# Earlier release of a PSUM pair in the convolution stages, and transposes over two banks, in a hybrid decoder layer

## The chip, the cores and the metric

The kernel runs on all 8 cores of one Trainium2 chip, each core on its own share of the tokens, with no exchange between them. The metric is the time on the device of the slowest core, in microseconds. Two dies hold cores 0 to 3 and 4 to 7.

## What is computed

One decoder layer with two parts, on new sequences (4 of 2048 tokens) and on 128 running ones (8 tokens each, with state). The change lies in the causal depthwise convolution of the first part's x, B and C columns:

```python
h = rms_norm(x, p["norm_mix_pre"])
proj = h @ p["w_in"]                      # gMLP u, v | SSD z | SSD x,B,C | dt
...
xbc, new_conv = causal_depthwise_conv(xbc, conv_state, conv_w, conv_b)   # 4 taps
xbc = jax.nn.silu(xbc)
...
y, new_state = ssd_scan(xs, dt, a, bm, cm, ssm_state)                    # Mamba-2, chunks of 128
y = y * silu(z); y = group_rms_norm(y) * norm_w
mix = concat([gate_out, y]) @ p["w_out"];  x = x + rms_norm(mix)
f = conv_ffn(rms_norm(x));                 x = x + rms_norm(f)
```

`new_conv` holds the last 3 rows of the convolution's input, for the new sequences and for each running one; both are outputs.

## The kernel before, in words

Each core works through 16 stages in a fixed order (`STAGES`): n1, L1, L2, xA, zA, sA, gA, wA, xB, zB, sB, gB, wB, up, dA, dB. A and B are the two groups of token columns of a core (A 512 and B 640, the latter with 128 columns of running sequences); L1 and L2 are "light" passes over 512 columns each that only build the state which comes into A. Each engine has a program of its own, written out in order by hand (`pe_...`, `act_...`, `dve_...`, `pool_...`), and engines meet in semaphores: an event is recorded with `ev`, and `of` gives the count to wait for. `mm` counts TensorE's large products, `sx` its small ones, `de` and `dq` VectorE's events, `aq` and `ae` ScalarE's, `po` GpSimd's.

**The x stages** (L1, L2, xA, xB) run over blocks of 128 channels, one block a unit: 20 units in L1 and L2, 24 in xA and xB. For a unit u

- TensorE (`pe_xunit`, line 491) multiplies 16 blocks of weights into 1 bank (L1) or 2 banks (the others, 32 matmuls) of PSUM banks 0 to 3. `pe_pair` gives out the banks in turn, so with two banks a unit has to wait until the unit before the last has given its pair back, by the event `tap` of VectorE.
- ScalarE (`act_tap0`) reads the pair twice, into `cacc` (line 1178, the newest tap with the bias) and `caccb` (1183 or 1185, the next tap). In xB four small copies follow: the running sequences' 128 columns into `xh` (1194), their old 3 rows beside them (1195), the last three prompt rows into `hist_s` (1196) and the new 3 rows into `sconv` (1198), which waits for the copy of line 1195. Then comes the event `tap0`.
- VectorE (`dve_taps`) waits for `tap0` and adds the other two taps of the prompt columns, from PSUM (line 1655, twice); in xB three dependent taps of the running columns follow, from `xh` in SBUF (line 1663). After the last one comes the event `tap`.
- GpSimd (`pool_conv`, line 2287) waits for `tap` and adds `caccb` to `cacc`; ScalarE (`act_silu`) applies SiLU to the sum, one unit later.

xB also carries the end of group A's first part, one column block f of 16 at a time: VectorE scales `mo` (line 2056, units 5 to 20), GpSimd adds the residual (`pool_x1`, line 2333, units 5 to 20), ScalarE squares it (`act_sqx`, line 1472, units 6 to 21) and GpSimd adds up the squares (`pool_accx`, line 2041, units 8 to 22). VectorE also makes `csT` from PSUM in units 5, 7, 9, 11 and 13. GpSimd issues the weights' transfers at every odd unit (line 2277, four slots).

**The light stages** have more: after SiLU TensorE transposes the unit (`pe_lite_T`, line 540) into PSUM bank 6, VectorE evacuates that (`dve_evT`, lines 1673, 1681 and 1683, event `evT`), and TensorE multiplies the outcome into the chunk states in bank 7 (`pe_lite_St`, lines 556 and 559). On TensorE each unit u is followed by the transposes of unit u−2 and the states of unit u−3. Bank 5 takes the dt product (`pe_dt`, line 442) at the start of each x stage and the decay sums, which ScalarE has read with the event `etot`. The last transposes of L1 and L2 (units 18 and 19) lie in the next stage (`pe_lite_tail`).

The wait that gives out the pair, and what ends a unit on VectorE:

```python
r0 = pe_pair(pe, runs[0][1], len(runs) == 2, de, "tap", g, c)     # pe_xunit
v.wait_ge(aq.h, aq.of("tap0", g, c))                              # dve_taps
o = v.scalar_tensor_tensor(out, src, w(3 - d), out, MUL, ADD)     # d = 2, 3: line 1655
o = v.scalar_tensor_tensor(a3, xh[u % 2][:, :, 3 - d:11 - d], w(3 - d), a3, MUL, ADD)   # line 1663
o.then_inc(de.h, de.ev("tap", g, c))
```

Of the kernel before, what the change touches and what calls it, by code (L numbers as in the profile page):

```python
# [104 lines left out]
def emit(nc, tables, strict):  # L105
# [252 lines left out]
    def bf(ap):  # L358
        return ap.bitcast(BF16)
# [125 lines left out]
    def pe_xunit(pe, g, u, half, W):  # L485
        c = ORD[g][u]
        runs = XCH[g][0]
        r0 = pe_pair(pe, runs[0][1], len(runs) == 2, de, "tap", g, c)
        for c0, n in runs:
            for k in range(16):  # L490
                o = pe.matmul(psf[:, r0:r0 + n], W[:, (half * 16 + k) * 128:(half * 16 + k + 1) * 128], H[g][:, k, c0:c0 + n],  # L491
                              start=(k == 0), stop=(k == 15))
            r0 += n
        o.then_inc(mm.h, mm.ev("x", g, c))

    def pe_xhalf(pe, u, half, W, second):

        g = "L1"
        c = ORD[g][u]
        if not second:  # L500
            r0 = pe_pair(pe, 512, False, de, "tap", g, c)
        else:
            r0 = region["tap", g, c]
        c0 = 256 if second else 0
        for k in range(16):
            if second and k % 4 == 0:
                pe.wait_ge(dq.h, dq.of("hTq", k // 4))
            o = pe.matmul(psf[:, r0 + c0:r0 + c0 + 256], W[:, (half * 16 + k) * 128:(half * 16 + k + 1) * 128],
                          H[g][:, k, c0:c0 + 256], start=(k == 0), stop=(k == 15))
        if second:  # L510
            o.then_inc(mm.h, mm.ev("x", g, c))
# [3 lines left out]
    def pe_first(pe):  # L515
# [11 lines left out]
            pe_xhalf(pe, u, u, early[0], True)  # L527
        wfree[0] = mm.n

    def pe_lite_T(pe, g, u):  # L530
        c = ORD[g][u]
        pe.wait_ge(aq.h, aq.of("silu", g, c))
        if u >= 1:
            pe.wait_ge(de.h, de.of("evT", g, ORD[g][u - 1]))
        elif g == "L2":
            pe.wait_ge(de.h, de.of("evT", "L1", ORD[g][19]))
        src = xsl[u % 3]
        dst = bf(ps[:, 6, 0:256])
# [630 lines left out]
    def act_tap0(a, g, u):  # L1169
# [4 lines left out]
        if u >= 3:  # L1174
            a.wait_ge(aq.h, aq.of("silu", g, ORD[g][u - 3]))
        a.wait_ge(mm.h, mm.of("x", g, c))
        r = region["tap", g, c] + lead
        a.activation(cacc[u % 3][:, 0:w], psf[:, r:r + w], AF.Identity, bias=scw[:, c, 4:5], scale=scw[:, c, 3:4])  # L1178
        if u >= 2:
            a.wait_ge(po.h, po.of("conv", g, ORD[g][u - 2]))  # L1180
# [5 lines left out]
        if s:  # L1186
            x3 = psf[:, r + npr:r + npr + 128].rearrange("p (j t) -> p j t", t=8)
            hs = sconv[:, c, :].rearrange("p (j k) -> p j k", k=3)
            h = xh[u % 2]
            if u == 0:  # L1190
                a.wait_ge(aux_in.h, aux_in.of("sconv"))
            if u >= 2:
                a.wait_ge(de.h, de.of("tap", g, ORD[g][u - 2]))
            a.copy(h[:, :, 3:11], x3)
            a.copy(h[:, :, 0:3], hs).then_inc(aq.h, aq.ev())
            a.copy(hist_s[:, c, :], psf[:, r + npr - 3:r + npr])
            a.wait_ge(aq.h, aq.n)
            o = a.copy(hs, x3[:, :, 5:8])
        o.then_inc(aq.h, aq.ev("tap0", g, c))

    def act_silu(a, g, u):
# [440 lines left out]
    def dve_taps(v, g, u):  # L1642
# [1 line left out]
        ac = cacc[u % 3]  # L1644
        w = lambda kk: scw[:, c, kk:kk + 1]
        runs, lead, npr, s = XCH[g]
        bk = psf[:, region["tap", g, c]:region["tap", g, c] + lead + npr + (128 if s else 0)]
        v.wait_ge(aq.h, aq.of("tap0", g, c))
        for d in (2, 3):
            t = ac if d == 2 else caccb[g][u % 2]  # L1650
# [2 lines left out]
            else:  # L1653
                out, src = t[:, d:npr], bk[:, 0:npr - d]
            o = v.scalar_tensor_tensor(out, src, w(3 - d), out, MUL, ADD)  # L1655
        if not s:
            o.then_inc(de.h, de.ev("tap", g, c))
            return
        a3 = ac[:, npr:npr + 128].rearrange("p (j t) -> p j t", t=8)
        for d in (1, 2, 3):  # L1660
            if d > 1:
# [1183 lines left out]
```

## Time and profile before

| what | value |
|---|---|
| time, median of 3 runs | 2492.08 us (2491.72 to 2493.51) |
| the profiled execution | 2493.6 us; its span on core 7, the slowest, 2492.1 us |
| spans of the cores | 2465.2 (core 5) to 2492.1 us |
| TensorE busy | 2294.8 us (92% of the span), mean granted clock 0.973 |
| VectorE, ScalarE, GpSimd busy | 1366.3 (55%), 868.9 (35%), 676.8 us (27%) |
| chain that ended last, by engine | TensorE 70%, VectorE 11%, DMA 7%, issue 5%, ScalarE 4% |
| L1, L2, xA | some 50 to 336 us of the span |
| xB, then zB | 752.9 to 884.6 us, then to 985 us |

All profiles here are of core 7. The stages' limits differ, so what counts for a change is the stage that it touches: which wait ends last there. Times of the timelines are us from the span's start; an operation on VectorE or ScalarE may start some 0.1 us before the one ahead of it has ended.

### The profile page before, as it was taken

What the parts mean: (1) busy time and instruction counts of PE and PEld (TensorE: products, weight loads), DVE (VectorE), ACT (ScalarE), POOL (GpSimd) and SP (SyncE); (2) the same over time, 40 slices, a digit from 0 to 9 for tenths busy, and PEclk for the clock granted to TensorE, in tenths of its full rate; (3) what the DMA queues carried; (4) which work ended last, traced back from release to release, by engine and by line L of the source; (5) the groups of instructions that cost most, each with busy time, mean ns of one, the idle gap of its engine ahead of it and who ended that gap; (6) DMA issues with size and microseconds to landing.
All of it is one profiled execution on the core that took longest, in us unless ns stands there. A gap on an engine that the chain in (4) does not pass through costs nothing.

```text
span 2492.1 us, 44740 instructions; the slowest of 8 cores (2465.2 to 2492.1 us)
## 1 busy us (share of the span) xinstructions
PE 2294.8 (92%) x15985; PEld 1483.0 (60%) x15985; DVE 1366.3 (55%) x2733; ACT 868.9 (35%) x1592; POOL 676.8 (27%) x753
## 2 busy tenths in 40 slices
PE   5888998889998898887999999999999999999994
PEld 4467886558445565545767545555555666446763
DVE  4668534774235734875421496888888885000113
ACT  3665643542226533553121343333333332111111
POOL 1336522550002823551100140222221210010223
PEclk8999999999999999998989999999999999999997
DMA  9785788935996975855659899766655895987996
GB/s 218 129 169 106 129 164 130 123 90 136 189 157 128 193 138 96 128 128 186 171 104 182 167 194 187 158 159 161 161 140 123 188 185 119 176 153 131 174 197 159
DMA packets 83338, 381.55 MB, mean 153 GB/s; under 512 B 9904, under 2 KB 18352, under 8 KB 58032
## 3 DMA queue, kind: packets, MB, share of 16 engines
q0 software_dynamic: 43952, 283.27, 63.8%
q1 hardware_dynamic: 34560, 78.63, 10.9%
q10 hardware_dynamic: 4608, 16.78, 1.8%
q8 instruction: 132, 2.16, 0.4%
q14 instruction: 86, 0.70, 0.1%
HBM read 576.88 MB, written 59.85 MB: 256 GB/s over the span
## 4 chain that ended last, share of the span: by engine, by line
PE 70%; DVE 11%; DMA 7%; issue 5%; ACT 4%; POOL 1%; DVEq 0%; SPq 0%; ACTq 0%; POOLq 0%
PE psum L978 23%; PE psum L922 10%; PE psum L1001 9%; PE psum L491 6%; PE psum L860 5%; PE psum L623 5%; PE psum L683 4%; DMA t_x1r<-x_A 2%; DMA t_wslot<-w_down 2%; DVE t_caccb L1655 1%; DMA x_B<-t_mo 1%; DVE t_cacc L1663 1%; PE psum L1021 1%; DVE t_mix L1885 1%; DVE t_fa L2100 1%
## 5 line engine op out<-in xcount | busy, mean ns | idle before, releaser
L978 PE MATMUL psum<-t_h,t_wslot 128*128 128x324 bf16 (+2 forms) x4224 | 695.8, 326 | 3.4 <-DVE t_fa L2111 2.7
L978 PEld LDWEIGHTS psum<-t_h,t_wslot 128*128 128x128 bf16 x4224 | 409.9, 97 | 288.8 <-issue 4.5
L1001 PE MATMUL psum<-t_actT,t_wslot 128*128 128x321 bf16 (+1 forms) x1936 | 323.8, 329 | 8.0 <-DMA t_wslot<-w_down 6.3
L1496 ACT ACTIVATE t_fa<-psum,t_cpk 128x510 f32<-128x510 f32 (+2 forms) x264 | 175.5, 671 | 416.8 <-PE psum L978 285.2
L1001 PEld LDWEIGHTS psum<-t_actT,t_wslot 128*128 128x128 bf16 x1936 | 188.3, 97 | 143.9 <-issue 12.7
L922 PE MATMUL psum<-t_mix,t_wslot 128*128 128x321 bf16 (+1 forms) x1536 | 258.3, 331 | 5.1 <-ACT t_accw L1445 3.1
L922 PEld LDWEIGHTS psum<-t_mix,t_wslot 128*128 128x128 bf16 x1536 | 151.5, 99 | 110.3 <-issue 7.7
L2167 DVE TENSOR_TENSOR t_accf<-t_accf,t_sqf 128x510 f32<-128x510 f32 (+2 forms) x32 | 23.7, 741 | 325.7 <-ACT t_sqf L1524 325.7
L2100 DVE SCALAR_TENSOR_TENSOR t_fa<-psum,t_cpk,t_fa 128x510 f32<-128x510 f32 (+2 forms) x264 | 150.3, 569 | 75.2 <-ACT t_fa L1496 74.0
L2287 POOL TENSOR_TENSOR t_cacc<-t_cacc,t_caccb 128x512 f32<-128x512 f32 (+2 forms) x88 | 117.0, 1331 | 221.0 <-DVE t_caccb L1655 120.8
L2111 DVE SCALAR_TENSOR_TENSOR t_fa<-psum,t_cpk,t_fa 128x510 f32<-128x510 f32 (+2 forms) x264 | 150.3, 569 | 19.0 <-DVE t_fa L2100 0.9
L2277 POOL DMA_DIRECT2D t_wslot<-w_up x62 | 34.8, 561 | 426.0 <-PE psum L978 385.0
L1655 DVE SCALAR_TENSOR_TENSOR t_cacc<-psum,t_cpk,t_cacc 128x512 f32<-128x512 f32 (+2 forms) x88 | 65.8, 747 | 126.1 <-ACT t_caccb L1183 67.7
L1520 ACT COPY t_fo<-psum 128x321 f32<-128x321 f32 (+1 forms) x48 | 23.0, 480 | 319.2 <-PE psum L1001 290.5
L491 PE MATMUL psum<-t_hL,t_wslot 128*128 128x258 bf16 (+2 forms) x896 | 133.7, 307 | 0.0
L491 PE MATMUL psum<-t_hB,t_wslot 128*128 128x322 bf16 (+1 forms) x768 | 108.8, 300 | 16.3 <-DVE t_cacc L1663 16.3
L2277 POOL DMA_DIRECT2D t_wslot<-w_down x64 | 34.1, 533 | 284.3 <-PE psum L1001 230.7
L1178 ACT ACTIVATE t_cacc<-psum,t_cpk 128x512 f32<-128x512 f32 (+2 forms) x88 | 70.9, 805 | 108.2 <-PE psum L491 99.5
L491 PEld LDWEIGHTS psum<-t_hL,t_wslot 128*128 128x128 bf16 x896 | 86.8, 99 | 35.4
L491 PEld LDWEIGHTS psum<-t_hB,t_wslot 128*128 128x128 bf16 x768 | 73.3, 97 | 52.3 <-issue 22.9
L2030 DVE TENSOR_TENSOR t_accw<-t_accw,t_sqw 128x512 f32<-128x512 f32 (+1 forms) x30 | 22.8, 760 | 127.4 <-ACT t_sqw L1445 127.3
L491 PE MATMUL psum<-t_hA,t_wslot 128*128 128x259 bf16 (+1 forms) x768 | 87.6, 275 | 1.7 <-DVE t_caccb L1655 1.6
(315 smaller groups left out, 3626.5 us busy)
## 6 DMA issues: line engine op xcount, KB each, us to landing
t_wslot<-w_up POOLq DMA_DIRECT2D x62, 1024.0 KB, 11.3
t_wslot<-w_in POOLq DMA_DIRECT2D x60, 1024.0 KB, 10.1
t_wslot<-w_down POOLq DMA_DIRECT2D x64, 704.0 KB, 8.6
t_wslot<-w_out POOLq DMA_DIRECT2D x32, 1024.0 KB, 11.5
t_wslot<-w_v POOLq DMA_DIRECT2D x16, 1024.0 KB, 10.0
t_wslot<-w_ub POOLq DMA_DIRECT2D x16, 1024.0 KB, 6.1
t_sj<-sstT POOLq DMA_DIRECT2D x32, 512.0 KB, 10.6
o_sst_s<-t_sj ACTq DMA_DIRECT2D x32, 512.0 KB, 6.5
```

The lines of the kernel that those rows point to most:

```text
L491: o = pe.matmul(psf[:, r0:r0 + n], W[:, (half * 16 + k) * 128:(half * 16 + k + 1) * 128], H[g][:, k, c0:c0 + n], start=(k == 0), stop=(k = ...
L623: o = pe.matmul(bk[:, 0:n], W[:, kk * 128:(kk + 1) * 128], H[g][:, k, c0:c0 + n], start=(k == 0), stop=(k == 15))
L683: o = pe.matmul(bk, h[:, k, c0:c0 + 128], W[:, (k % 8) * 512:(k % 8 + 1) * 512], start=(k == 0), stop=(k == 15))
L860: o = pe.matmul(bk[:, 0:n], W[:, kk * 128:(kk + 1) * 128], H[g][:, k, c0:c0 + n], start=(k == 0), stop=(k == 15))
L922: o = pe.matmul(bk[:, 0:n], W[:, k * 128:(k + 1) * 128], mix[g][:, k, c0:c0 + n], start=(i == 0), stop=(i == 31))
L978: o = pe.matmul(bk[:, 0:n], W[:, kk * 128:(kk + 1) * 128], h[:, k, c0:c0 + n], start=(k == 0), stop=(k == 15))
L1001: o = pe.matmul(bk[ck][:, 0:n], W[:, k * 128:(k + 1) * 128], actT[g][:, kk, c0:c0 + n], start=(kk == 0), stop=(kk == 43))
L1496: a.activation(fa[q][z][:, o0:o0 + w], pb("fconv", g, c, z, ck)[:, 2:2 + w], AF.Identity, bias=fcw[:, ch, 3:4], scale=fcw[:, ch, 2:3]).the ...
L1655: o = v.scalar_tensor_tensor(out, src, w(3 - d), out, MUL, ADD)
L2100: v.scalar_tensor_tensor(out, bk[:, 1:1 + npr], w(1), out, MUL, ADD).then_inc(dq.h, dq.ev())
L2111: o = v.scalar_tensor_tensor(out, bk[:, 0:npr], w(0), out, MUL, ADD)
L2287: pl.tensor_tensor(cacc[u % 3][:, o:npr], cacc[u % 3][:, o:npr], caccb[g][u % 2][:, o:npr], ADD).then_inc(po.h, po.ev("conv", g, c))
```

## The change

It has four parts.

1. VectorE gets a new event `read` behind its second tap from PSUM, and the pair goes back to TensorE on that event instead of `tap`. In L1, L2 and xA the two are the same instruction; in xB `read` comes ahead of the three taps of line 1663. With it TensorE gets two further waits for `tap0` in xB and at the first two column blocks of zB.
2. In xB ScalarE makes the two copies that read PSUM first (`hist_s`, then `xh`), gives `tap0` there, and makes the other two behind it; the new 3 rows are now copied from `xh`. They have an event of their own, `hist`, for which VectorE waits ahead of line 1663.
3. In L1 and L2 the transposes of the odd units 5 to 17 go to bank 5 (`T_bank`), the others to bank 6. The transposes of units 6 to 18 wait for the evacuation of the unit before the last instead of the last, and those of unit 5 for `etot`.
4. As bank 5 is the dt product's too, `pe_dt` at L2 and at xA waits for the evacuation of unit 17 of the stage before.

```diff
@@ pe_dt
         pe.wait_ge(dq.h, dq.of("hT", g, 1))
+        if g in ("L2", "A"):
+            pe.wait_ge(de.h, de.of("evT", BEHIND[g], ORD["L1"][17]))
@@ pe_xunit
-        r0 = pe_pair(pe, runs[0][1], len(runs) == 2, de, "tap", g, c)
+        if XCH[g][3] and u >= 2:
+            pe.wait_ge(aq.h, aq.of("tap0", g, ORD[g][u - 2]))
+        r0 = pe_pair(pe, runs[0][1], len(runs) == 2, de, "read", g, c)
@@ pe_lite_T
+    def T_bank(u):
+        return 5 if u % 2 and 5 <= u <= 17 else 6
+
...
-        if u >= 1:
+        if u == 5:
+            pe.wait_ge(aq.h, aq.of("etot", g))
+        elif 6 <= u <= 18:
+            pe.wait_ge(de.h, de.of("evT", g, ORD[g][u - 2]))
+        elif u >= 1:
             pe.wait_ge(de.h, de.of("evT", g, ORD[g][u - 1]))
...
-        dst = bf(ps[:, 6, 0:256])
+        dst = bf(ps[:, T_bank(u), 0:256])
@@ pe_z
+                if g == "B" and c < 2 and ck == 0:
+                    pe.wait_ge(aq.h, aq.of("tap0", g, ORD[g][22 + c]))
@@ act_tap0
-            a.copy(h[:, :, 3:11], x3)
+            a.copy(hist_s[:, c, :], psf[:, r + npr - 3:r + npr])
+            a.copy(h[:, :, 3:11], x3).then_inc(aq.h, aq.ev("tap0", g, c))
             a.copy(h[:, :, 0:3], hs).then_inc(aq.h, aq.ev())
-            a.copy(hist_s[:, c, :], psf[:, r + npr - 3:r + npr])
             a.wait_ge(aq.h, aq.n)
-            o = a.copy(hs, x3[:, :, 5:8])
+            a.copy(hs, h[:, :, 8:11]).then_inc(aq.h, aq.ev("hist", g, c))
+            return
@@ dve_taps
+        o.then_inc(de.h, de.ev("read", g, c))
         if not s:
-            o.then_inc(de.h, de.ev("tap", g, c))
+            de.at["tap", g, c] = de.n
             return
+        v.wait_ge(aq.h, aq.of("hist", g, c))
@@ dve_evT
-        T = bf(ps[:, 6, 0:256])
+        T = bf(ps[:, T_bank(u), 0:256])
```

The order on ScalarE, one unit of xB (names: `psum` the pair, `t_sconv` the running sequences' 3 rows). Before:

```order
L1178 ACTIVATE t_cacc<-psum,t_cpk 128x640 [waits act_step,gemm_done]
L1183 ACTIVATE t_caccb<-psum,t_cpk 128x512 [waits pool_step]
L1194 COPY t_xh<-psum 128x16x8 [waits dve_evac]
L1195 COPY t_xh<-t_sconv 128x16x3
L1196 COPY t_hist_s<-psum 128x3
L1198 COPY t_sconv<-psum 128x48 [waits act_step]
L1220 ACTIVATE t_xs<-t_cacc 128x640 [waits pool_step]
```

and now:

```order
L1191 ACTIVATE t_cacc<-psum,t_cpk 128x640 [waits act_step,gemm_done]
L1196 ACTIVATE t_caccb<-psum,t_cpk 128x512 [waits pool_step]
L1207 COPY t_hist_s<-psum 128x3 [waits dve_evac]
L1208 COPY t_xh<-psum 128x16x8
L1209 COPY t_xh<-t_sconv 128x16x3
L1211 COPY t_sconv<-t_xh 128x48 [waits act_step]
L1234 ACTIVATE t_xs<-t_cacc 128x640 [waits pool_step]
```

The copy into `hist_s` has moved from third place to first, and the last copy reads `t_xh` instead of PSUM; `tap0` is now given by the second of the four.

The order on VectorE in the same place, with the next unit's first tap. Before:

```order
L1655 SCALAR_TENSOR_TENSOR t_caccb<-psum,t_cpk,t_caccb 128x512
L1663 SCALAR_TENSOR_TENSOR t_cacc<-t_xh,t_cpk,t_cacc 128x128
L1663 SCALAR_TENSOR_TENSOR t_cacc<-t_xh,t_cpk,t_cacc 128x128 [waits dve_step] x2
L2056 SCALAR_TENSOR_TENSOR t_mo<-t_mo,t_cpk,t_rsw 128x512
L1655 SCALAR_TENSOR_TENSOR t_cacc<-psum,t_cpk,t_cacc 128x512 [waits act_step]
```

and now:

```order
L1669 SCALAR_TENSOR_TENSOR t_caccb<-psum,t_cpk,t_caccb 128x512
L1679 SCALAR_TENSOR_TENSOR t_cacc<-t_xh,t_cpk,t_cacc 128x128 [waits act_step]
L1679 SCALAR_TENSOR_TENSOR t_cacc<-t_xh,t_cpk,t_cacc 128x128 [waits dve_step] x2
L2072 SCALAR_TENSOR_TENSOR t_mo<-t_mo,t_cpk,t_rsw 128x512
L1669 SCALAR_TENSOR_TENSOR t_cacc<-psum,t_cpk,t_cacc 128x512 [waits act_step]
```

Nothing has moved; the first of the three taps has a wait for ScalarE of its own, and the row ahead of it now gives the pair back.

The order on TensorE at the start of xA (`t_hA` is group A's normalized input). Before:

```order
L556 MATMUL psum<-t_xdl,t_BtL 128x128 x2
L559 MATMUL psum<-t_xdl,t_BtL 128x128
L442 MATMUL psum<-t_wdt,t_hA 128x32 [waits stage_end_act,stage_end_dve,stage_end_pool,pool_step,dve_step]
L442 MATMUL psum<-t_wdt,t_hA 128x32 x63
L491 MATMUL psum<-t_hA,t_wslot 128x259 [waits w_loaded0,dve_evac]
```

and now:

```order
L567 MATMUL psum<-t_xdl,t_BtL 128x128 x2
L570 MATMUL psum<-t_xdl,t_BtL 128x128
L444 MATMUL psum<-t_wdt,t_hA 128x32 [waits stage_end_act,stage_end_dve,stage_end_pool,pool_step,dve_step,dve_evac]
L444 MATMUL psum<-t_wdt,t_hA 128x32 x63
L495 MATMUL psum<-t_hA,t_wslot 128x259 [waits w_loaded0,dve_evac]
```

The dt product has one wait more, for VectorE's evacuation, and everything of the stage stands behind it on TensorE.

## Rows read from the trace of the kernel before

**Rows 1.** Waits of PE, 749 to 885 us: engine line waited for, us, times, longest.
```profile
PE psum L491 <- DVE t_cacc L1663: 16.3, 19, 1.8
```

**Rows 2.** Window of xB's units 8 to 21: length, busy us (x) by engine, clock, DMA, GB/s.
```profile
808.80:884.50 75.70, 63.67 (x448) 42.51 (x448) 57.42 (x87) 45.28 (x112) 60.11 (x49) 1.00 0.91 186
```

**Rows 3.** Timeline, one unit of xB: start, us, engine, line, operation, [idle before <-releaser].
```profile
855.53 1.26 POOL L2041 TENSOR_TENSOR t_accw<-t_accw,t_sqw 128x512 f32<-128x512 f32 x1
855.61 2.24 DVE L1663 SCALAR_TENSOR_TENSOR t_cacc<-t_xh,t_cpk,t_cacc 128x128 f32<-128x128 f32 x3
...
857.77 0.74 DVE L2056 SCALAR_TENSOR_TENSOR t_mo<-t_mo,t_cpk,t_rsw 128x512 f32<-128x512 f32 x1
858.00 1.64 POOL L2287 TENSOR_TENSOR t_cacc<-t_cacc,t_caccb 128x512 f32<-128x512 f32 x1 [0.70 <-DVE t_cacc L1663]
...
858.11 4.55 PE L491 MATMUL psum<-t_hB,t_wslot 128*128 128x322 bf16 x32 [0.76 <-DVE t_cacc L1663]
...
858.80 0.27 ACT L1194 COPY t_xh<-psum 128x128 f32<-128x128 f32 x1
...
859.29 0.20 ACT L1198 COPY t_sconv<-psum 128x48 f32<-128x48 f32 x1
...
859.61 1.27 POOL L2333 TENSOR_TENSOR t_mo<-t_mo,t_xr 128x512 f32<-128x512 f32 x1
```

**Rows 4.** Line L1663: its operation, count, ns min/median/max, first and last start.
```profile
L1663 DVE SCALAR_TENSOR_TENSOR t_cacc<-t_xh,t_cpk,t_cacc x72: 341/351/1348, 765.4 to 888.4; 128x128 f32<-128x128 f32 x72
```

**Rows 5.** Timeline, VectorE against GpSimd a few units earlier.
```profile
836.53 1.49 POOL L2287 TENSOR_TENSOR t_cacc<-t_cacc,t_caccb 128x512 f32<-128x512 f32 x1 [0.72 <-DVE t_cacc L1663]
...
836.93 1.65 DVE L2056 SCALAR_TENSOR_TENSOR t_mo<-t_mo,t_cpk,t_rsw 128x512 f32<-128x512 f32 x1
...
839.82 2.11 DVE L1663 SCALAR_TENSOR_TENSOR t_cacc<-t_xh,t_cpk,t_cacc 128x128 f32<-128x128 f32 x3
840.00 1.31 POOL L2041 TENSOR_TENSOR t_accw<-t_accw,t_sqw 128x512 f32<-128x512 f32 x1
```

**Rows 6.** Timeline, second taps and the TensorE units behind them, entry of xB.
```profile
764.75 0.74 DVE L1655 SCALAR_TENSOR_TENSOR t_caccb<-psum,t_cpk,t_caccb 128x512 f32<-128x512 f32 x1
...
766.92 4.55 PE L491 MATMUL psum<-t_hB,t_wslot 128*128 128x322 bf16 x32 [1.77 <-DVE t_cacc L1663]
...
797.14 0.74 DVE L1655 SCALAR_TENSOR_TENSOR t_caccb<-psum,t_cpk,t_caccb 128x512 f32<-128x512 f32 x1
...
799.30 8.94 PE L491 MATMUL psum<-t_hB,t_wslot 128*128 128x322 bf16 x64 [1.15 <-DVE t_cacc L1663]
```

**Rows 7.** Timeline, the last units of xB.
```profile
876.19 0.74 DVE L1655 SCALAR_TENSOR_TENSOR t_caccb<-psum,t_cpk,t_caccb 128x512 f32<-128x512 f32 x1
...
879.36 4.55 PE L491 MATMUL psum<-t_hB,t_wslot 128*128 128x322 bf16 x32 [0.74 <-DVE t_cacc L1663]
```

**Rows 8.** Timeline, the starts of L2 and of xA.
```profile
139.16 1.75 PE L442 MATMUL psum<-t_wdt,t_hL 128*128 128x32 bf16 x64 [1.66 <-DVE t_hL L1610]
...
140.25 0.67 DVE L1683 TENSOR_TENSOR t_xdl<-psum,t_sm 128x512 bf16<-128x512 bf16 x1
...
156.71 0.38 PE L540 MATMUL psum<-t_identb,t_xsl 128*128 128x128 bf16 x4 [2.49 <-ACT t_xsl L1215]
...
242.39 0.68 DVE L1683 TENSOR_TENSOR t_xdl<-psum,t_sm 128x512 bf16<-128x512 bf16 x1
...
242.44 1.79 PE L442 MATMUL psum<-t_wdt,t_hA 128*128 128x32 bf16 x64 [2.13 <-POOL t_h L2311]
```

**Rows 9.** Line L540 (the transposes), its idle time by releaser: us, times.
```profile
  DVE t_xdl L1683: 5.9, 9
```

**Rows 10.** Windows at L2's start and in L2, columns as in rows 2.
```profile
139.00:145.00 6.00, 5.84 (x107) 5.44 (x108) 2.35 (x6) 1.22 (x3) 1.26 (x1) 1.00 1.04 222
195.00:201.20 6.20, 4.17 (x40) 3.54 (x40) 6.20 (x11) 3.94 (x8) 3.38 (x6) 1.00 0.72 149
201.20:207.20 6.00, 5.96 (x41) 4.66 (x42) 6.00 (x10) 0.95 (x3) 3.75 (x7) 0.72 0.27 40
```

More of the change, by code:

```diff
@@ L500, in pe_xhalf @@
         if not second:
-            r0 = pe_pair(pe, 512, False, de, "tap", g, c)
+            r0 = pe_pair(pe, 512, False, de, "read", g, c)
         else:
-            r0 = region["tap", g, c]
+            r0 = region["read", g, c]
         c0 = 256 if second else 0
@@ L1176, in act_tap0 @@
         a.wait_ge(mm.h, mm.of("x", g, c))
-        r = region["tap", g, c] + lead
+        r = region["read", g, c] + lead
         a.activation(cacc[u % 3][:, 0:w], psf[:, r:r + w], AF.Identity, bias=scw[:, c, 4:5], scale=scw[:, c, 3:4])
@@ L1646, in dve_taps @@
         runs, lead, npr, s = XCH[g]
-        bk = psf[:, region["tap", g, c]:region["tap", g, c] + lead + npr + (128 if s else 0)]
+        bk = psf[:, region["read", g, c]:region["read", g, c] + lead + npr + (128 if s else 0)]
         v.wait_ge(aq.h, aq.of("tap0", g, c))
```

## The prediction

> **What bounds the kernel now.** I read the waits of TensorE first, then the timeline of one unit of stage xB, then the starts of the stages L2 and xA. In xB (24 units of 32 matmuls) TensorE waits 19 times for the end of VectorE's line 1663, 16.3 us in all [rows 1]. That looks like the prize. A unit's matmuls take 4.55 us alone and 4.47 us in a row (8.94 us for 64) [rows 3, 6]; but units 8 to 21 (448 matmuls) take 75.7 us, 5.41 each, at a granted clock of 1.00, the 2.4 GHz level [rows 2]. The reader is to see in the timeline what sets that. VectorE's three taps of line 1663 read and write SBUF only, 0.35 us each by their median [rows 4]. At 855.61 they take 2.24 us: the first (up to 1.35 us) waits until GpSimd's add at 855.53 has ended at 856.79. VectorE's line 2056 at 836.93 likewise takes 1.65 us and ends 0.56 us after GpSimd's add (836.53 + 1.49 = 838.02). The other way round GpSimd's add at 858.00 takes 1.64 us for 1.27, since VectorE's line 2056 runs until 858.51 [rows 3, 5]. So VectorE's operations with two SBUF inputs and GpSimd's adds exclude each other. Laid end to end, one unit reads: add 1.26, rest of line 1663 1.06, line 2056 until 858.51 (0.66), rest of the first add 1.13, second add 1.27. That is 5.38, less some 0.07 of overlap at the seams: 5.31, the whole period of such a unit; the few csT pieces of units 9 to 13 make the rest of the 5.41. **TensorE's wait is a follower there, for 14 of the 24 units.**
>
> **Part 1, the pair given back at the second tap, entry of xB.** Units 0 to 7 have no accumulating add on GpSimd, so the loop of ScalarE, VectorE and TensorE binds. A unit starts 0.26 us after line 1663 has ended (858.11 against 855.61 + 2.24 = 857.85 [rows 3]), so for unit 2, at 766.92, that was 766.66. The second tap of unit 0 ends at 764.75 + 0.74 = 765.49. ScalarE's four copies now run 0.69 us (858.80 to 859.49) before VectorE may start; the new order lets it go after two of them, 0.4 us at most (one ends 0.27 after its start, the other, of three columns, costs some 0.13 ahead of it): 0.29 us sooner [rows 3]. Unit 2 then starts at 765.49 − 0.29 + 0.26 = 765.46, 1.46 sooner [rows 6]. Behind it ScalarE's table loads and copies bind as before, only shifted. At unit 8 the release counts once more: 799.30 waits for line 1663 of unit 6 (ended 799.04), whose second tap ended at 797.88, so 1.16 us plus 0.29 sooner [rows 6], of which unit 7's own matmuls leave some 1.1. Sum −2.5.
>
> **Part 2, units 8 to 21.** Nothing is taken from the two engines' SBUF work here, so the period stays near 5.31 whatever TensorE does. What can change is where line 1663 falls. At 839.82 its first tap slipped in between two adds of GpSimd (the second, at 840.00, took 1.31 instead of 1.26) and the group ended 0.62 us after that add (841.93 against 841.31); at 855.61 it came 0.08 after the add had begun and ended 1.06 after it [rows 3, 5]. Being 0.29 us sooner, it slips in more often, each time for 0.44. Bounds: 0, and 14 × 0.44 = 6.2. I take 4 to 5 of the 14, as every second unit already has the good place where the csT pieces pushed it: −2.0.
>
> **Part 3, the end of xB.** Unit 23 starts at 879.36, after line 1663 of unit 21 (ended 879.36 − 0.26 = 879.10); the second tap of it ended at 876.19 + 0.74 = 876.93 [rows 7]. Released there, and 0.29 sooner, TensorE ends the stage 2.4 us earlier relative to the other engines. It then runs two columns of zB and meets VectorE, which must have evacuated column 0 before column 2. VectorE and ScalarE get unit 23 sooner too, but its line 1663 waits for GpSimd's last add. I take −1.9 between −1.6 (what unit 23's add can gain) and −2.4.
>
> **Part 4, transposes in two banks (L1, L2).** They stop waiting for the evacuation of the one before: 5.9 us in 9 waits on line L540 [rows 9]. But the state matmuls right behind them (pe_lite_St) wait for that same evacuation, so TensorE gains only the four transposes' own time, some 0.22 us (0.38 at 156.71, a part of it under the next matmuls [rows 8]). And where these waits are, VectorE is busy without a gap (6.20 of 6.20 us [rows 10]) and sets the pace. I take 0, bounds −2.0 (9 × 0.22) and 0. Cover: VectorE; if that were gone it would be the −2.0.
>
> **Part 5, the new wait ahead of the dt matmuls.** They now wait for the evacuation of the transposes of unit 17 (bank 5 is theirs). At L2 that ends at 140.25 + 0.67 = 140.92, against a start of dt at 139.16: 1.84 later, with the whole stage's matmuls queued behind it. What hides it is TensorE's 2.49 us wait at 156.71 for ScalarE: cost 0, up to 1.84 if the cover goes. At xA the evacuation ends at 243.07, against 242.44: with its transposes 0.2 sooner, 0.5 later, and nothing covers it [rows 8]. +0.5, bounds 0 and 0.7. The waits for tap0 and for etot are over before they are asked for: 0.
>
> **Sum.** −2.5 − 2.0 − 1.9 + 0 + 0.5 = −5.9. The profiled execution took 2493.6 us (span 2492.1), so 2487.7; the median of the runs is 1.5 lower, **2486.2 us**. TensorE-bound stages follow, so I let all of it last to the end. The bounds of the parts give 2481 to 2490.
>
> The Trainium skill (SBUF — State Buffer, "SBUF: two separate sides") says that the pair of ports which VectorE and GpSimd share is an exclusive lock held for the full instruction, taken by a VectorE operation with two SBUF inputs too, and that the loser fully blocks. By that to the letter a unit would need 3 × 1.27 + 3 × 0.35 + 0.74 = 5.6 us, and part 2 would give nothing. The trace agrees on the exclusion, but not on the whole length: 5.31, since a blocked operation has only 0.56 of its 0.74 left.
>
> **Rivals.** (a) *The shared port holds the rate exactly*: the first tap never slips in more often, part 2 is 0. For it: line 1663 was blocked in the last five units, too. Against: the 839.82 row. Then −3.9: 2488.2; with L2's cover partly gone, 2490. Chance 0.27. The Trainium skill's rule above would have it so. (b) *TensorE's wait was real*: the 16.3 us go, with 0.5 lost in xA: 2476.3. For it: the waits' list. Against: GpSimd and VectorE show no free port time. A part of it (half, 2483) would need line 2056 and the adds to overlap. Chance 0.08. (c) *Slower, by the clock at the start of L2*: TensorE's idle ahead of dt grows from 1.66 to 3.5 us. After a wait in L2 the granted clock averaged 0.72 over 6.0 us at 201.2 (its 1.2 GHz level for part of it); after the 1.66 at 139.16 it stayed at 1.00 [rows 8, 10]. If it fell for all of 139.16 to 156.71 (15.1 us of work, 2.49 of wait), 15.1 is paid twice: 15.1 + 1.8 − 2.5 = +14.4, less 5.9: 2500.6. It decides from 6.6 us of work at the lower level. Against: the same or longer waits elsewhere cost little. Chance 0.06. (d) *The change releases nothing*, because GpSimd's adds and ScalarE's squares close the loop without TensorE, in the entry too: only +0.5 and noise, 2492.6. Against: part 1's rows, where GpSimd idles. Chance 0.06. My own case has 0.53.
>
> **Numbers.** 0.2% is 5 us, about what a measurement of this kernel can tell from no change, so 2487.1 is the border and my case stands 0.9 beyond it. Of its 0.53 I give 0.38 to faster and 0.15 to same; (b) is faster; (a) is 0.22 same and 0.05 faster; (d) same; (c) slower. Faster 0.51, same 0.43, slower 0.06. Range 2480.5 to 2491.0: my case, (a), and the near half of (b).
>
> **What would show it.** Unit 2 of xB some 1.5 us sooner, unit 8 some 2.5; TensorE's waits on line 1663 in xB replaced by fewer on line 1655's second tap; the period of units 17 to 21 between 4.9 and 5.3, not 4.5; dt of xA at about +0.5, of L2 at +1.8 with a shorter wait at its first transposes. A period of 4.5 to 4.7 would prove (b), exactly 5.31 (a). The prediction is wrong if xB shrinks by less than 3 or over 9 us, or if L1, L2 and xA together change by over 1 us.

## The result, and the profile after

The changed kernel took 2488.2 us (median of 20 executions) beside 2493.9 us for the kernel before on the same chip (20 executions). In some executions one die, or both, shows a lower clock and the time is up to 15% longer, and the ratios here and all that follows leave these out. The ratio is 0.9978, with a 95% interval of 0.9969 to 0.9986, so 5.5 us less (3.5 to 7.7). That is faster by about the 0.2% that can be told from no change. The profiled execution of the change has spans from 2469.8 (core 6) to 2493.1 us (core 2). The slowest core's span is no measure of 5 us: the stages behind `up` differ by more than that between cores and runs. What is read from traces below is therefore the length of a stage on each of the 8 cores.

| mean over 8 cores, us | before | after | difference | forecast |
|---|---|---|---|---|
| L1 and L2 (dt of L1 to dt of xA) | 191.7 | 196.0, again 193.6 | +4.3, again +1.9 | +0.5 |
| xA (dt to first matmul of zA) | 94.4 | 93.8, again 94.1 | -0.6, again -0.3 | 0 |
| xB (dt to first matmul of zB) | 131.2 | 125.35, again 125.3 | -5.8, again -5.9 | -6.4 |
| zB and sB | 251.5 | 251.0, again 251.1 | -0.5, again -0.5 | 0 |

"Again" is a second profiled execution of the same kernel (the run e12 below). The forecast's +0.5 is the wait ahead of xA's dt, so it falls in the first row, which ends at that dt. Over all kernels below zB and sB together have means from 249.3 to 251.5 us, so their -0.5 says nothing. The prediction named a sign of being wrong that did come: L1, L2 and xA together changed by over 1 us (+1.6 in the second execution, +3.7 in the first).

The wait of TensorE for VectorE over xB, 753 to 882 us, core 7 of the changed kernel (engine, line waited for, us, times, longest), to be set beside [rows 1]:

```profile
PE psum L495 <- DVE t_caccb L1669: 9.6, 13, 1.3
```

The window of core 7 with the last units (columns as in [rows 2]):

```profile
812.00:881.50 69.50, 60.66 (x429) 40.53 (x426) 56.46 (x84) 42.99 (x105) 57.59 (x47) 1.00 0.85 195
```

TensorE now waits 13 times for the second tap, 9.6 us, where it waited 19 times for the last one, 16.3 us. From unit 10 to zB it needs 73.1 us where it needed 75.7 (882.28 less 809.2, and 884.59 less 808.92); the window of [rows 2] holds TensorE's units 10 to 23, in which VectorE and GpSimd work on units 8 to 21. Two units from the timeline of core 7:

```profile
850.84 2.22 DVE L1679 SCALAR_TENSOR_TENSOR t_cacc<-t_xh,t_cpk,t_cacc 128x128 f32<-128x128 f32 x3
851.15 1.31 POOL L2057 TENSOR_TENSOR t_accw<-t_accw,t_sqw 128x512 f32<-128x512 f32 x1
851.18 4.55 PE L495 MATMUL psum<-t_hB,t_wslot 128*128 128x322 bf16 x32 [0.31 <-DVE t_caccb L1669]
...
856.05 1.27 POOL L2057 TENSOR_TENSOR t_accw<-t_accw,t_sqw 128x512 f32<-128x512 f32 x1
856.19 2.19 DVE L1679 SCALAR_TENSOR_TENSOR t_cacc<-t_xh,t_cpk,t_cacc 128x128 f32<-128x128 f32 x3
...
856.52 3.18 PE L495 MATMUL psum<-t_hB,t_wslot 128*128 128x322 bf16 x22 [0.80 <-DVE t_caccb L1669]
```

At 850.84 VectorE's first running tap (one of the three taps on the running sequences' columns, line 1663 before, 1679 now) slips in ahead of GpSimd's accumulating add, which then takes 1.31 us instead of 1.27, and the three taps end 0.60 us after it; at 856.19 the tap comes 0.14 us too late and is blocked, and they end 1.06 us after the add. The units alternate: the starts 846.32, 851.18, 856.52, 861.38, 866.74, 871.58 and 876.95 are 4.86, 5.34, 4.86, 5.36, 4.84 and 5.37 apart, 10.2 for two units instead of 10.62. The rest is in the entry and in L2, which the experiments take apart.

### The profile page after: what moved, and what is told of

It reads as the page before. It is cut to its first block, busy times and chain, and to the rows that moved or that the text cites. A ratio compares the mean times of both kernels' runs of the same rounds, so it can differ in the third digit from the quotient of the medians.

```text
span 2493.1 us, 44691 instructions; the slowest of 8 cores (2469.8 to 2493.1 us)
## 1 busy us (share of the span) xinstructions
PE 2308.7 (93%) x15886; PEld 1493.0 (60%) x15985; DVE 1369.6 (55%) x2733; ACT 868.3 (35%) x1592; POOL 676.4 (27%) x753
## 4 chain that ended last, share of the span: by engine, by line
PE 74%; DVE 10%; issue 6%; ACT 4%; DMA 3%; POOL 1%; SPq 0%; DVEq 0%; ACTq 0%; POOLq 0%
PE psum L991 23%; PE psum L1014 12%; PE psum L935 10%; PE psum L495 7%; PE psum L873 5%; PE psum L636 5%; PE psum L696 4%; PE psum L1034 1%; DMA t_wslot<-w_down 1%; DVE t_mix L1901 1%; DMA t_xst<-xl 1%; DMA x_B<-t_mo 1%; DVE t_caccb L1669 1%; DVE t_fa L2116 1%; ACT L1125 1%
## 5 line engine op out<-in xcount | busy, mean ns | idle before, releaser
L991 PE MATMUL psum<-t_h,t_wslot 128*128 128x512 bf16 (+2 forms) x4209 | 694.8, 326 | 3.7 <-DVE t_fa L2127 2.1
L1014 PE MATMUL psum<-t_actT,t_wslot 128*128 128x321 bf16 (+1 forms) x1936 | 342.0, 342 | 5.7 <-DMA t_wslot<-w_down 3.9
L1014 PEld LDWEIGHTS psum<-t_actT,t_wslot 128*128 128x128 bf16 x1936 | 195.7, 101 | 152.2 <-issue 10.7
L2303 POOL TENSOR_TENSOR t_cacc<-t_cacc,t_caccb 128x512 f32<-128x512 f32 (+2 forms) x88 | 117.2, 1333 | 213.4 <-DVE t_caccb L1669 118.0
L2293 POOL DMA_DIRECT2D t_wslot<-w_up x62 | 34.8, 561 | 428.0 <-PE psum L991 386.7
## 6 DMA issues: line engine op xcount, KB each, us to landing
t_sj<-sstT POOLq DMA_DIRECT2D x32, 512.0 KB, 10.1
```

What stands on the lines that cost most here:

```text
L991: o = pe.matmul(bk[:, 0:n], W[:, kk * 128:(kk + 1) * 128], h[:, k, c0:c0 + n], start=(k == 0), stop=(k == 15))
L1014: o = pe.matmul(bk[ck][:, 0:n], W[:, k * 128:(k + 1) * 128], actT[g][:, kk, c0:c0 + n], start=(kk == 0), stop=(kk == 43))
L2303: pl.tensor_tensor(cacc[u % 3][:, o:npr], cacc[u % 3][:, o:npr], caccb[g][u % 2][:, o:npr], ADD).then_inc(po.h, po.ev("conv", g, c))
```

## The experiments

There are twelve of them. The table gives **unit starts** in us behind the start of xB's dt, read from TensorE's timelines. One thing has to be held apart first. On some cores the granted clock of xB's first 13 us is 0.77 to 0.78, and there unit 2 starts at 13.5 to 13.7 in every kernel. On the others the clock is 0.87 to 0.90 and unit 2 starts at 12.0 to 13.1, or, where a load for ScalarE's first copy is late, at up to 14.0. So I compare cores of the first kind (0.77), of which before has five; each row is the mean over such cores. In each kernel but e6 their xB agrees within 0.25 us.

| cores at 0.77 | unit 2 | 5 | 6 | 8 | 10 | 12 | 18 | 23 | zB |
|---|---|---|---|---|---|---|---|---|---|
| before | 13.6 | 30.5 | 35.9 | 46.0 | 55.6 | 66.9 | 99.5 | 126.0 | 131.3 |
| the change | 13.6 | 30.3 | 34.7 | 44.4 | 53.1 | 63.1 | 95.2 | 120.9 | 126.3 |
| e3, release only | 13.6 | 30.1 | 34.8 | 44.5 | 53.2 | 63.7 | 96.4 | 122.6 | 127.8 |
| e4, ScalarE's order only | 13.6 | 30.2 | 35.7 | 45.6 | 54.8 | 66.2 | 98.3 | 124.1 | 129.4 |
| e5, one running tap | 13.6 | 30.3 | 34.7 | 44.4 | 53.2 | 62.0 | 89.9 | 111.8 | 117.2 |
| e7, GpSimd writes only | 13.7 | 30.4 | 34.7 | 44.5 | 53.2 | 62.8 | 92.0 | 115.0 | 120.3 |
| e8, third tap on VectorE | 13.7 | 29.6 | 34.0 | 43.6 | 53.5 | 63.1 | 91.3 | 113.7 | 119.2 |

**e1, the parts for xB alone.**

```diff
-        if g in ("L2", "A"):
-            pe.wait_ge(de.h, de.of("evT", BEHIND[g], ORD["L1"][17]))
...
-        if u == 5:
-            pe.wait_ge(aq.h, aq.of("etot", g))
-        elif 6 <= u <= 18:
-            pe.wait_ge(de.h, de.of("evT", g, ORD[g][u - 2]))
-        elif u >= 1:
+        if u >= 1:
             pe.wait_ge(de.h, de.of("evT", g, ORD[g][u - 1]))
...
-        dst = bf(ps[:, T_bank(u), 0:256])
+        dst = bf(ps[:, 6, 0:256])
```

> The change without its parts for the stages L1 and L2 (one bank for the transposes, no wait ahead of dt). Theory T1 (all of the gain is made in xB; the other parts are worth 0 to +0.7 us): xB, from its dt to zB's first matmuls, 4.9 to 6.5 us shorter than before on every core, as with the whole change; time 2492.1 - 6 = 5.5 to 6.5 us below before (ratio 0.9974 to 0.9978), equal to the whole change or up to 0.7 us better; L1, L2 and xA within 0.5 us of before on the cores whose granted clock there is as before. Rival T2 (the two banks bring a part of the gain, up to 9 waits of 0.65 us): only 2 to 4 us below before. In the profiled execution of the change cores 0 and 1 had a granted clock of 0.8 in L1 and L2; if the new wait or the two banks cause it, it is not seen here; if it is chance, it may be.

Ratio 0.9976 (0.9961 to 0.9990). xB is 126.3 at the lower clock and 124.7 to 125.8 at the higher; L1 and L2 take 192.1 us, xA 94.0. T1 holds: all of the gain is made in xB.

**e2, the parts for L1 and L2 alone** (the reverse of e1, on the kernel before).

> The kernel before with the parts for L1 and L2 alone (transposes in two banks, the wait ahead of dt in L2 and xA). T1: nothing or a small loss: 0 to +0.7 us (ratio 1.0000 to 1.0003), xB as before within 0.5 us; the waits on the transposes go (5.9 us before) and the state matmuls wait longer by as much (some 4 us). T2: 2 to 4 us below before (ratio 0.9984 to 0.9992). A lower granted clock in L1 and L2 on some cores, in this run and not in the other three of its batch, would speak for the wait ahead of dt.

Ratio 1.0004 (0.9994 to 1.0013); L1 and L2 192.6 us, 0.9 longer. xB is 129.8 on four cores and up to 131.6 on the rest, much as before at the higher clock (129.8 and, where the load is late, 131.7). T2 is out, and the traces show why: as means over the cores, TensorE's idle time ahead of the transposes of L1 and L2 falls from 14.1 to 6.1 us, and that ahead of the state matmuls behind them rises from 3.6 to 10.1. The clock at L2's start fell on all 8 cores; more on this at e10.

**e3, the release alone, and e4, ScalarE's order alone.**

First e3, on the kernel before (the second hunk stands behind the second wide tap), then e4, on e1:

```diff
-        r0 = pe_pair(pe, runs[0][1], len(runs) == 2, de, "tap", g, c)
+        r0 = pe_pair(pe, runs[0][1], len(runs) == 2, de, "read", g, c)
...
+        o.then_inc(de.h, de.ev("read", g, c))
```

```diff
-        r0 = pe_pair(pe, runs[0][1], len(runs) == 2, de, "read", g, c)
+        r0 = pe_pair(pe, runs[0][1], len(runs) == 2, de, "tap", g, c)
...
-        o.then_inc(de.h, de.ev("read", g, c))
```

> The kernel before with the pair given back behind VectorE's second tap and nothing else; ScalarE's copies stay in their old order. T1: xB shorter by 1.2 us at the entry, 1.2 at the end and by some 1 to 2 us in between: 3 to 4.5 us in all (ratio 0.9982 to 0.9988). T3 (the earlier start of VectorE's taps behind ScalarE's second copy is what counts, since TensorE does not bind): at most 1.5 us. T4 (TensorE's wait was real all along and the pair is all that counts): as the whole change, 5 to 6.5 us.

> The kernel before with ScalarE's copies in the new order and VectorE released behind the second of them; the pair is given back behind the last tap, as before. T1: the taps start 0.3 to 0.4 us sooner, and slip in between GpSimd's adds more often: xB 1.5 to 2.5 us shorter (ratio 0.9990 to 0.9994). T3: most of the change's effect, 4 to 6 us. T4: 0.3 us at most. The effects of this run and of the release alone should add up to that of the change within 1 us under T1.

The ratios were 0.9995 (0.9983 to 1.0008) and 0.9991 (0.9977 to 1.0005): neither can be told from no change by its time. The traces can: at equal clock xB is 3.5 us shorter with the release alone and 1.9 with the order alone, 5.4 together, against 5.0 with both. And they show where. The release brings 3.3 of its 3.5 us by unit 12, and 0.2 behind it; the order brings 0.8 by unit 12 and 1.1 behind it. So both reasons are real and T1's totals hold. Its places do not: it had 1.2 us of the release's gain at the end of xB, and none is there.

**e5, two of VectorE's three running taps left out.**

```diff
-        for d in (1, 2, 3):
-            if d > 1:
-                v.wait_ge(dq.h, dq.n)
-            o = v.scalar_tensor_tensor(a3, xh[u % 2][:, :, 3 - d:11 - d], w(3 - d), a3, MUL, ADD)
-            if d < 3:
-                o.then_inc(dq.h, dq.ev())
+        o = v.scalar_tensor_tensor(a3, xh[u % 2][:, :, 2:10], w(2), a3, MUL, ADD)
```

> The changed kernel without two of VectorE's three taps on the 128 last columns in xB (the first is left, so those columns of the convolution are incomplete). These taps run 0.1 us or more behind the point where the pair is given back. T1 (the SBUF operations of VectorE and GpSimd exclude each other, and set the period of units 8 to 21): 0.7 us less of such work per unit, so the period falls from 5.1 towards what TensorE needs (4.47 to 4.55), and xB to 115 to 119 us from the mean of 125.35 over the cores of the change. T5 (the loop through TensorE, ScalarE and VectorE's second tap sets the period, GpSimd does not): 124 us or more.

The kernel leaves out two taps of the running columns, so their result is wrong. From unit 10 to 23 it takes 58.7 us, 4.51 a unit, where the change takes 67.8: TensorE's own 4.47 to 4.55 is reached. xB is 117.2 (115.6 to 118.1 at the higher clock, mean 116.7). These taps run behind the point of release, and yet TensorE gains 9 us: T5 is out.

**e6, the accumulating adds cut to one column.**

```diff
-            pl.tensor_tensor(a[:, :], a[:, :], CH["A"]["sq"][f % 2][:, :], ADD).then_inc(po.h, po.ev("accx", f))
+            pl.tensor_tensor(a[:, 0:1], a[:, 0:1], CH["A"]["sq"][f % 2][:, 0:1], ADD).then_inc(po.h, po.ev("accx", f))
```

> The changed kernel with GpSimd's accumulating adds in xB cut to one column (the sum of squares for the norm of A is wrong; 15 adds of 1.29 us are gone). T1: the period of units 8 to 21 falls to what TensorE needs, xB 115 to 118 us (14 units of 5.1 become 4.5). T5: 124 us or more.

xB 118.8 as a mean (116.5 to 120.4), over the 118 that I gave as the end. From unit 10 to 18 it takes 35.9 us, 4.49 a unit, on every core. Behind that GpSimd is so early that its other add waits for the residual's load; the groups of GpSimd on core 6, 812 to 870 us, have it:

```profile
L2349 POOL TENSOR_TENSOR t_mo<-t_mo,t_xr 128x512 f32<-128x512 f32 x12 | 15.4, 1282 | 9.2 <-DMA t_xr<-xra 6.4 <-DVE t_mo L2072 2.8
```

**e7, the same adds replaced by writes.** It tells the shared port of VectorE and GpSimd from GpSimd's time.

```diff
-            a = CH["A"]["acc"]
-            pl.tensor_tensor(a[:, :], a[:, :], CH["A"]["sq"][f % 2][:, :], ADD).then_inc(po.h, po.ev("accx", f))
+            q = CH["A"]["sq"][f % 2]
+            pl.memset(q[:, :], 1.0).then_inc(po.h, po.ev())
+            pl.wait_ge(po.h, po.n)
+            pl.memset(q[:, :], 1.0).then_inc(po.h, po.ev("accx", f))
```

> The changed kernel with each accumulating add on GpSimd replaced by two writes of a constant over the same tile, one behind the other (no sum of squares): GpSimd is as busy or nearly so, but reads nothing. T1, if it is the reads that exclude VectorE: xB 116 to 120 us, and VectorE's first running tap is no longer stretched while GpSimd writes. T6 (any operation of GpSimd excludes VectorE's): the running taps are stretched during the writes too, and xB stays at 123 to 125 us if the two writes take some 1.2 us. T7 (GpSimd's own time is what counts, not the port): the same 123 to 125 us, but with running taps of 0.35 us.

The timeline of core 3, GpSimd's two writes beside VectorE:

```profile
846.06 1.26 DVE L1679 SCALAR_TENSOR_TENSOR t_cacc<-t_xh,t_cpk,t_cacc 128x128 f32<-128x128 f32 x3
846.19 0.53 POOL L2057 MEMSET t_sqw<- 128x512 f32 x1
846.84 0.52 POOL L2059 MEMSET t_sqw<- 128x512 f32 x1
```

The three taps take 1.26 us while GpSimd writes beside them from 846.19 to 847.36; beside a reading add they took 2.2. Over all cores 168 running taps ran beside such a write and beside no add, and took 340 to 353 ns each. xB is 120.3 (mean 119.5). GpSimd's two writes occupy 1.17 us of the 1.27 that the add took, and still 6.0 us are gained. GpSimd's add, which reads SBUF, shuts VectorE's taps out, and its writes do not: T6 and T7 are out. The Trainium skill (SBUF — State Buffer, "SBUF: two separate sides") says the same: a VectorE operation with two SBUF inputs is shut out only by a GpSimd operation that reads SBUF; by that rule, the trace agrees.

**e8, the third wide tap on VectorE: a candidate.**

In xB `act_tap0` makes no activation into `caccb`, and `act_silu` waits for `tap`. The taps and GpSimd's add:

```diff
-        for d in (2, 3):
-            t = ac if d == 2 else caccb[g][u % 2]
+        for d in ((1, 2, 3) if s else (2, 3)):
+            t = ac if s or d == 2 else caccb[g][u % 2]
+            if s and d > 1:
+                v.wait_ge(dq.h, dq.n)
...
-            pool_conv(pl, g, u)
+            if g == "A":
+                pool_conv(pl, g, u)
```

> A candidate. The changed kernel with all three wide taps of xB on VectorE (from PSUM into the one accumulator, each behind the one before), so that ScalarE's second activation and GpSimd's joining add are gone in xB. VectorE has 0.75 us more per unit, of which one input is in PSUM; GpSimd has 1.27 us less, and the running taps no longer meet its joining add. T1: the work with two inputs in SBUF falls by 1.27 us per unit, so another bound takes over: TensorE's 4.5 or VectorE's own 3 x 0.75 + 3 x 0.35 + 0.74 + small waits = 4.2 to 4.5. The loop from the end of a unit's matmuls to the hand-back grows by 0.15 us at the entry. xB 117 to 121 us, time 4 to 8 us below the change and 10 to 13 below before (ratio 0.9948 to 0.9960). T5: the longer chain on VectorE makes xB 1 to 4 us longer than in the change.

Ratio to before 0.9919 (0.9889 to 0.9948). That is below the 0.9948 to 0.9960 expected, but three of the eight executions of before beside it took 2505.8 to 2510.4 us; against the other five (2493.0 to 2495.6) the ratio is 0.9945. xB is 119.2 at the lower clock, 7.1 below the change. Core 0, VectorE and TensorE:

```profile
840.40 11.82 PE L495 MATMUL psum<-t_hB,t_wslot 128*128 128x322 bf16 x83 [0.33 <-DVE t_cacc L1676]
...
842.31 2.46 DVE L1676 SCALAR_TENSOR_TENSOR t_cacc<-psum,t_cpk,t_cacc 128x512 f32<-128x512 f32 x3
...
843.65 1.27 POOL L2066 TENSOR_TENSOR t_accw<-t_accw,t_sqw 128x512 f32<-128x512 f32 x1
844.69 1.28 DVE L1688 SCALAR_TENSOR_TENSOR t_cacc<-t_xh,t_cpk,t_cacc 128x128 f32<-128x128 f32 x3
```

VectorE has more work, and TensorE here runs 83 matmuls without a gap (4.64 us a unit from unit 10 to 23): three taps that read PSUM take 2.46 us, undisturbed by the GpSimd add beside them, and the running taps (1.28 us) meet only the last 0.23 us of that add. ScalarE lost an activation and GpSimd an add in one edit; how much each brought was not taken apart. T5 is out.

**e9, e10, e11, e12: the wait ahead of dt.** By now L1 and L2 had been slower in every kernel with the parts for them. e9 is e8 with e1's edit. e10 and e11 part the wait from the banks: e10 uses the second bank only up to unit 15, whose evacuation is over when dt asks for it. e12 is the change itself again.

e10's edit on the change (e11 is e1 with the wait ahead of dt kept):

```diff
-            pe.wait_ge(de.h, de.of("evT", BEHIND[g], ORD["L1"][17]))
+            pe.wait_ge(de.h, de.of("evT", BEHIND[g], ORD["L1"][15]))
-        return 5 if u % 2 and 5 <= u <= 17 else 6
+        return 5 if u % 2 and 5 <= u <= 15 else 6
...
-        elif 6 <= u <= 18:
+        elif 6 <= u <= 16:
```

> A candidate: the kernel with the third tap on VectorE in xB, and without the change's parts for L1 and L2 (one bank for the transposes, no wait ahead of dt). So far L1 and L2 together took 193.2 us as a mean over the cores in the five kernels that have these parts, but for the profiled execution of the change, and 191.3 in the four that don't. Theory C (the new wait costs 1.9 us and then the clock: granted 0.72 over the first 6 us of L2 on nearly every core with it, 1.00 on 25 of 32 without): L1 and L2 191 to 192 us, xA 0.3 us longer, time 1 to 2 us below the third tap alone, ratio to before 0.990 to 0.9945. Theory D (these differences are chance): L1 and L2 192.5 to 193.5.

> The change, but with the second bank used up to unit 15 only, so that dt of L2 and xA waits for the evacuation of unit 15, which is over by then. Theory C: the idle time ahead of dt of L2 is back at 1.8 us (3.8 in the change), the granted clock of the first 6 us of L2 is 1.00 on most cores, L1 and L2 together take 191 to 191.8 us. Theory E (the two banks themselves cost the time, by crowding VectorE at the end of L1): 193 us, with the clock still at 0.72. xB as in the change, 124.7 to 126.3 us.

> The change with one bank for the transposes, and yet the wait ahead of dt. Theory C: idle 3.8 us ahead of dt of L2, the granted clock 0.72 over the first 6 us of L2 on nearly every core, L1 and L2 together 193 to 193.7 us. Theory E: 191 to 192 us.

> The changed kernel itself again, beside the others on one chip. If the granted clock of 0.8 on cores 0 and 1 over L1 and L2 was chance, it is at 0.95 or more there now, and L1 and L2 take 193.2 us; if the change causes it, some core shows it again and 196 us come back. Ratio to before 0.997 to 0.9985, 6 to 9 us above the candidate with the third tap on VectorE.

| kernels | L1 | L2 | both | clock over L2's first 6 us |
|---|---|---|---|---|
| without the late wait: before, e1, e3, e4, e9, e10 | 90.1 | 101.4 | 191.5 (190.2 to 192.1) | 1.00 on 43 of 48 cores |
| with it: e2, e5, e6, e7, e8, e11, e12 | 91.5 | 101.7 | 193.3 (192.6 to 193.8) | 0.60 to 0.75 on 56 of 56 |

These are means over the cores and kernels, in us, with the range of the kernels' means; the change's first profiled execution (196.0) is left out. e10 has the banks and no late wait: 192.0, a little over the 191.8 given as theory C's end. e11 has the wait and not the banks: 193.3. So it is theory C; D (e9 took 191.4) and E are out. TensorE's pause ahead of L2's dt is 1.66 to 1.77 us without the late wait and 3.57 to 3.71 with it. TensorE of e10 at the start of L2, core 0:

```profile
139.05 1.75 PE L444 MATMUL psum<-t_wdt,t_hL 128*128 128x32 bf16 x64 [1.77 <-DVE t_hL L1624]
140.65 3.71 PE L495 MATMUL psum<-t_hL,t_wslot 128*128 128x258 bf16 x32
```

and the window behind it, columns as in [rows 2]:

```profile
139.10:145.10 6.00, 6.00 (x109) 5.55 (x110) 2.25 (x5) 1.43 (x3) 1.26 (x1) 1.00 1.05 178
```

TensorE of e11 in the same place, core 0:

```profile
138.91 1.80 PE L444 MATMUL psum<-t_wdt,t_hL 128*128 128x32 bf16 x64 [3.58 <-DVEq L356]
140.55 5.06 PE L495 MATMUL psum<-t_hL,t_wslot 128*128 128x258 bf16 x32
```

and its window:

```profile
138.90:144.90 6.00, 5.99 (x92) 4.96 (x93) 0.29 (x1) 0.78 (x2) 0.67 (x1) 0.72 1.03 189
```

After 1.77 us without work the clock here stays at its 2.4 GHz level and a unit takes 3.71 us; after 3.58 us it is at 1.2 GHz for a part of the next 6 us (0.72 on average) and the unit takes 5.06.

The ratios of e9, e10 and e12 to before, on one chip, are 0.9931 (0.9897 to 0.9965), 0.9958 (0.9935 to 0.9980) and 0.9954 (0.9932 to 0.9976). So the change itself came out 0.24% lower here than in its first measurement (0.9978), below the 0.997 to 0.9985 expected: a ratio of this kernel can move by that much from one set of executions to the next. Both candidates (e8 and e9) beat the kernel before. e9 and e12 ran side by side, and e9 took 2483.1 us as a median beside 2488.6 for e12 and 2487.4 for e10; in the traces it is 6.4 us shorter than e12 in xB and 2.1 in L1 and L2. e8 was taken on another chip, and whether e9 beats it is not shown by their times.

## Why the prediction was right, and where it was not

The total holds: forecast 2486.2 and -5.9, measured 2488.2 and -5.5, in the range. That is in part luck, for it is a sum of terms that missed and made up for each other. At equal clock xB gained 5.0 us where 6.4 were forecast, and L1 and L2 lost 1.9 where 0.5 were; the other 0.8 of xB, which the forecast did not have, came from the clock and a late load at its start.

- **Which limit binds where.** Right for units 12 to 23: e5, e6 and e7 each took work of VectorE or GpSimd with SBUF inputs away, behind the release, and TensorE ran up to 8 us shorter there, while the release alone brought only 0.2 there (e3). "A follower" held in that stretch. The prediction counted 14 units of it, TensorE's units 10 to 23. It did not hold for units 10 and 11, where the release alone brought 0.9 us: from unit 5 to 12 it brought 2.9, and rival (b), a real wait, is true of that stretch.
- **Part 1, entry, -2.5.** At equal clock unit 8 starts 1.6 us sooner and unit 10 2.5, so the size comes two units late. The step that failed is unit 2: 1.46 us sooner by the text, 0 on the cores at 0.77. [Rows 6] are a row of core 7, where ScalarE's copies had been held by a load, as on two cores of eight:

```profile
763.29 0.27 ACT L1194 COPY t_xh<-psum 128x128 f32<-128x128 f32 x1 [1.83 <-DMA t_sconv<-sconvT]
```

On such a core the step is right. Core 4 of the change had its copies held as long, 10.3 us behind dt as there (10.4), and its unit 2 starts at 12.4 instead of 14.0:

```profile
765.68 0.16 ACT L1207 COPY t_hist_s<-psum 128x3 f32<-128x3 f32 x1 [1.75 <-DMA t_sconv<-sconvT]
...
767.78 4.55 PE L495 MATMUL psum<-t_hB,t_wslot 128*128 128x322 bf16 x32 [0.17 <-issue]
```

On the other six cores of before TensorE reaches unit 2 without any wait listed, right behind the two matmuls of A's norm, as here on core 5 (12.1 us behind dt, as after the change), and the release has nothing to bring.

```profile
759.85 2.22 PE L491 MATMUL psum<-t_hB,t_wslot 128*128 128x322 bf16 x15
```

- **Part 2, -2.0.** Near in size: from unit 10 to 23 the change gains 2.6 us. But 1.3 of them lie between units 10 and 12, where the wait was still real; the slipping of the first tap is good for the 1.3 behind it, 0.42 for each pair of units in the last stretch, as the text priced it (0.44 each time).
- **Part 3, -1.9.** Missed: unit 23 to zB is no shorter than before (5.3 and 5.2), and e3's gain is 3.3 at unit 12 and 3.5 at unit 23 and at zB. So the earlier release brought next to nothing behind unit 12. The text counted the lead of TensorE over VectorE at unit 8 and a second time here.
- **Part 4, 0.** Right, and by its own reason: what the transposes no longer wait, the state matmuls wait (e2). e10, with the banks, took 192.0 us in L1 and L2, before 191.7.
- **Part 5, 0 at L2 and +0.5 at xA.** The step that failed is the cover. The 2.49 us wait at L2's first transposes was to hide the later dt, 1.84 us by the text (140.92 less 139.16 is 1.76), 2.04 as measured. The trace after has no wait there, as TensorE's timeline of core 7 shows (beside [rows 8]):

```profile
139.96 1.82 PE L444 MATMUL psum<-t_wdt,t_hL 128*128 128x32 bf16 x64 [3.70 <-DVEq L356]
...
156.07 0.39 PE L551 MATMUL psum<-t_identb,t_xsl 128*128 128x128 bf16 x4
```

The window from dt on, of the same core (columns as in [rows 10]):

```profile
139.90:161.90 22.00, 21.94 (x251) 19.59 (x252) 9.41 (x15) 14.03 (x26) 5.65 (x6) 0.92 0.79 184
```

The longer pause also let the clock fall, and that ate the cover. On core 7 the mean clock over 22 us is 0.92 for 1.00 before, which costs 22 x 0.08 = 1.8 us; over the cores and kernels it is 0.92 for 0.975, some 1.2 us. The cover was smaller too: TensorE's idle time in L2's first 25 us was 2.49 us on core 7, 1.6 as a mean over the cores (0 to 2.49), and is 0.0 on every core of the change. At xA the forecast held: the pause ahead of dt grew by 0.75 us (2.13 to 2.88), and xA itself came out 0.3 shorter. Together 2.0 + 1.2 - 1.6 + 0.75 = 2.4, measured +1.8 between the two groups of kernels; where the other 0.6 is won back is open.

Rival (c) named this mechanism and its place, but priced its clock at 15.1 us, and gave it 0.06; the fall happened on every core of every kernel with the wait. Against it stood that the same or longer waits elsewhere cost little. The trace of before says otherwise at the start of xA, right behind a pause of 2.13 us on core 7:

```profile
242.44:248.44 6.00, 6.00 (x91) 4.88 (x92) 0.93 (x3) 0.95 (x3) 5.26 (x12) 0.72 0.57 91
```

The bounds under the sum do not follow from the parts either: their most favourable values add up to -13.1 us, 2479, not 2481.

**Not settled.** The mean of xB fell by 5.8 us, at equal clock by 5.0. Some half of the other 0.8 is the late load: cores 2 and 7 of before take 131.7 us, where core 5 at the same clock takes 129.8; on core 4 of the change, held as long, xB takes 125.1 beside 124.8 on others at its clock. The rest is the clock of xB's first 13 us, higher on 6 of 8 cores after and on 3 of 8 before; over all kernels on 44 of 64 cores with the late wait and on 19 of 48 without. Whether a wait 600 us ahead has to do with it was not tried. In the first profiled execution of the change cores 0 and 1 had a clock of 0.8 from 49 to 190 us and took 204 and 206 us for L1 and L2; the other six average 193.0. None of the seven other executions with the wait showed it (e12 among them, 193.6 us), so the change alone does not bring it about; its cause is open.

## What to carry to other kernels

A wait that TensorE shows in the list may be real in one stretch of a stage and a follower in the next. Leave out work that lies behind the release: if TensorE gets faster all the same, another resource sets the period. A buffer's earlier release paid here only up to the unit where that other resource took over (3.3 of 3.5 us by unit 12), and nothing more at the end of the stage.

Look at more than one core before a row becomes a term of the sum: the 1.46 us of unit 2 were there on the two cores with a late load, and on none of the other six.

A new wait ahead of a pause in TensorE's work has two prices, the wait and the clock of the work behind it. Here 2.0 us more of pause came with some 1.2 us of clock, and used up a cover that would have hidden most of the wait alone. The second bank for the transposes brought nothing here, and cost time only through the wait of its next user.

## What was not expected of the hardware

Two writes of a constant by GpSimd (0.52 us each) beside VectorE's running taps left these at 0.35 us each; an add that reads made the first of them up to 1.29 us in the change. Wide taps with one input in PSUM stayed at 0.75 us beside GpSimd's adds (360 of them in e8 over all cores, mean 750 ns, longest 754).

TensorE's clock was sharper than the forecast took it. After pauses of 1.66 to 1.77 us ahead of L2 it was 1.00 over the first 6 us on 43 of 48 cores and 0.72 on the other five, so the length of the pause is not all that counts. After 3.18 to 3.71 us it was 0.60 to 0.75 on all 64. Ahead of xA, 2.13 to 2.24 us gave 0.72 to 0.78 on all 48 cores without the late wait, and 2.88 us gave 0.51 to 0.77 on the 64 with it.
